# Slot shares behind the first unit's gate products, routing ahead of chunk splits, and constant products on TensorE

**Profiler page.** How to read it: one execution, slowest core, us unless ns; L and a number is a source line. 1 busy time by engine, 2 the same in 40 slices (tenths; PEclk the granted TensorE clock), 3 DMA queues, 4 the chain that set the end, 5 groups by cost and what they waited for, 6 DMA issues and landing times.

```text
span 1901.0 us, 22980 instructions
## 1 busy us (share of the span) xinstructions
PE 1659.9 (87%) x8930; PEld 1288.1 (68%) x8970; DVE 1145.1 (60%) x1808; ACT 1029.3 (54%) x1841; POOL 148.9 (8%) x159
## 2 busy tenths in 40 slices
PE   5998788986799994789799998978999889999987
PEld 2776456775477773667678776866878657777866
DVE  1213995345488885685479997436854465355354
ACT  4223224635388884566567774535746546536573
POOL 0000010001100002110002333000010010000000
PEclk8999888998799997899889999997999999999999
DMA  8345688011799997110468882532045304414511
GB/s 327 133 149 203 237 306 352 1 45 45 298 391 422 420 421 269 67 45 1 155 223 326 297 304 111 199 112 88 1 152 190 133 27 176 163 68 176 188 67 44
DMA packets 54427, 348.59 MB, mean 183 GB/s; under 512 B 5681, under 2 KB 5681, under 8 KB 18481
## 3 DMA queue, kind: packets, MB, share of 16 engines
q1 hardware_dynamic: 47840, 322.63, 45.1%
q0 software_dynamic: 6480, 24.51, 3.4%
HBM read 317.75 MB, written 29.36 MB: 183 GB/s over the span
## 4 chain that ended last, share of the span: by engine, by line
PE 62%; DVE 17%; ACT 10%; DMA 5%; issue 3%; POOL 2%; SPq 0%; POOLq 0%; DVEq 0%; ACTq 0%
PE bank L1343 15%; PE bank L1345 14%; PE bank L1344 14%; DMA ring_float<-weights_dram 3%; DVE ring_float32r L2814 2%; DVE Z_float32r L2814 2%; DVE ring_float32r L2311 2%; ACT ring_high L706 2%; PE bank L1573 2%; PE bank L1376 1%; ACT arena_float L841 1%; ACT hT_float L754 1%; DVE hT_float L2519 1%; PE bank L1849 1%; PE bank L1775 1%
## 5 line engine op out<-in xcount | busy, mean ns | idle before, releaser
L2311 DVE TENSOR_TENSOR ring_float32r<-ring_float,ring_high 128x1024 fp32r<-128x1024 f32 x206 | 245.5, 1227 | 320.2 <-ACT ring_high L706 319.9
L706 ACT ACTIVATE ring_high<-ring_float 128x1024 fp32r<-128x1024 f32 x206 | 209.4, 1060 | 275.9 <-DMA ring_float<-weights_dram 273.2
L1343 PE MATMUL bank<-ring_high,x_float32r 128*128 128x512 f32 x608 | 242.0, 398 | 7.6 <-DVE mix_float32r L2350 4.3
L1344 PE MATMUL bank<-ring_float32r,x_float32r 128*128 128x512 f32 x608 | 238.8, 393 | 0.0
L1345 PE MATMUL bank<-ring_high,mix_float32r 128*128 128x512 f32 x576 | 226.3, 393 | 0.0
L2814 DVE TENSOR_TENSOR Z_float32r<-Z_float,arena_float32r 128x1024 fp32r<-128x1024 f32 x126 | 161.9, 1329 | 13.4 <-ACT arena_float32r L861 13.0
L1343 PE MATMUL bank<-ring_high,arena_float32r 128*128 128x512 f32 (+1 forms) x404 | 155.7, 386 | 15.5 <-DVE arena_float32r L2340 6.4
L2814 DVE TENSOR_TENSOR ring_float32r<-ring_float,ring_high 128x1024 fp32r<-128x1024 f32 x122 | 157.2, 1335 | 11.7 <-ACT ring_high L861 11.5
L1345 PE MATMUL bank<-ring_high,arena_float32r 128*128 128x512 f32 (+1 forms) x404 | 152.6, 378 | 0.0
L1344 PE MATMUL bank<-ring_float32r,arena_float32r 128*128 128x512 f32 (+1 forms) x404 | 152.5, 378 | 0.0
L1343 PEld LDWEIGHTS bank<-ring_high,x_float32r 128*128 128x128 f32 x608 | 114.1, 188 | 41.8 <-issue 6.6
(11 more groups left out here) (417 smaller groups left out, 3266.7 us busy)
## 6 DMA issues: line engine op xcount, KB each, us to landing
ring_float<-weights_dram SPq DMA_DIRECT2D x216, 1024.0 KB, 4.9
Z_float<-weights_dram SPq DMA_DIRECT2D x63, 1024.0 KB, 7.1
sent<-post_row SPq DMA_DIRECT2D x1, 11776.0 KB, 37.1
Z_float<-sent SPq DMA_DIRECT2D x23, 512.0 KB, 9.0
made<-mix_float POOLq DMA_DIRECT2D x23, 512.0 KB, 7.9
post_row<-norm_post_dram POOLq DMA_DIRECT2D x4, 512.0 KB, 4.4
small<-small_dram SPq DMA_DIRECT2D x1, 1072.0 KB, 10.1
x_float<-x_dram SPq DMA_DIRECT2D x1, 1024.0 KB, 5.7
```

The costliest lines, as they stand in the source:

```text
L706: nc.scalar.activation(ring_high[:, slot, half], ring[:, slot, half], ACT.Copy).then_inc(high_ready, 1)
L1343: nc.tensor.matmul(out, left[0], right[0], start=start, stop=False)
L1344: nc.tensor.matmul(out, left[0], right[1], start=False, stop=False)
L2311: ve.tensor_tensor(ring_low[:, slot, half], ring[:, slot, half], ring_high[:, slot, half], ALU.subtract).then_inc(low_ready, 1)
```

**Old kernel.**

- time, median of 3: 1904.12 us (1902.32 to 1906.14)
- profiled execution, its time: 1902.76 us
- profiled execution, its span: 1901.0 us
- TensorE busy: 1659.9 us, 87%
- VectorE (DVE) busy: 1145.1 us, 60%
- ScalarE (ACT) busy: 1029.3 us, 54%
- chain that ended last: PE 62%, DVE 17%, ACT 10%, DMA 5%

**Task.**

```python
def hier_moe(h, wg, bg, we, be, w_gate, w_up, w_down):
    g_logits = h @ wg + bg                      # 4 groups
    g_idx = argmax(g_logits)                    # one group for a token
    e_sel = (h @ we + be)[group g_idx]          # 4 experts of that group
    top_p, top_i = top_k(softmax(e_sel), 2)
    combine = one_hot(g_idx) * softmax(g_logits)[g_idx] * (top_p / sum(top_p) at top_i)
    for g in range(4):
        hid = silu(h @ w_gate[g]) * (h @ w_up[g]) * combine[:, g]
        out = out + hid @ w_down[g]
```

**Change tried.** It has four parts. In layer 0 VectorE routes before it splits two expert chunks, and ScalarE does the exponentials and the gate rows before its half of those splits. In layer 1 the share products follow the gate and up products of unit 0, and VectorE's copy of the shares moves accordingly. The high part of picked rows is made by ScalarE, after it has scaled both halves, where VectorE made it. Constant bf16 products (`keep_active`) on data that is not used are added in three places of TensorE's program.

```diff
 # ScalarE, grouped_experts, rows_out(j)
                         m.then_inc(gx_raw, 1)
+                    for h in range(2):
+                        half = slice(h * 512, (h + 1) * 512)
+                        act.wait_ge(gx_raw, 2 * j + h + 1)
+                        nc.scalar.activation(xT_high[j % 2][:, half], group_raw[:, half], ACT.Copy).then_inc(gx_high, 1)
 # ScalarE, first_layer, i == 0
                     logits_out(NT)
+                    route_exps(0)
+                    gate_row_copies(NT)
+                    whole["gates2", 0] = A.drains
                     chunk_high(STREAM["experts0"][0] + 1)
                     chunk_high(STREAM["experts0"][0] + 2)
-                    gate_row_copies(NT)
-                    whole["gates2", 0] = A.drains
-                    route_exps(0)
                     sparse_experts()
 # TensorE, grouped_experts
+                keep_active(bank[0], 5)
                 pick_rows(0)
-                shares(route[:, 480:480 + LT * EPG].rearrange("p (t e) -> p t e", t=LT))
+                keep_active(bank[0], 3)
                 for u in range(UNITS + 1):
...
                     if u < UNITS:
                         gate_up(u, 1)
+                    if u == 0:
+                        shares(route[:, 480:480 + LT * EPG].rearrange("p (t e) -> p t e", t=LT))
 # TensorE, first_layer (both layers)
                 project("first", T, [(T, 512)] * 2)
+                keep_active(bank[6], 20)
                 seen.next(normed_ready, T)
                 transposes(mix, T)
 # VectorE, grouped_experts
                 def rows_split(j):
...
-                        dve.wait_ge(gx_raw, 2 * j + h + 1)
-                        then(ve.tensor_copy(xT_high[j % 2][:, half], group_raw[:, half]))
+                        dve.wait_ge(gx_high, 2 * j + h + 1)
                         ve.tensor_tensor(xT_low[j % 2][:, half], group_raw[:, half], xT_high[j % 2][:, half],
                                          ALU.subtract).then_inc(gx_low, 1)
...
                 chunk_of_tile_low(UNIT_OF["up0", 1], 1)
-                then(ve.tensor_copy(slot_share, vbank()[:, 0:UNITS]), v_free)
                 for u in range(UNITS + 1):
...
                         chunk_of_tile_low(UNIT_OF["up1", u + 1], 1)
+                    if u == 0:
+                        then(ve.tensor_copy(slot_share, vbank()[:, 0:UNITS]), v_free)
 # VectorE, first_layer, i == 0
                     tokens(T)
-                    chunks_low(STREAM["experts0"][0] + 1, SLOTS - 1)
                     for _ in routing(0, T):
                         pass
                     spots = placing(T)
+                    chunks_low(STREAM["experts0"][0] + 1, SLOTS - 1)
                     place_weights(T, *spots)
```

More of the change, by code:

```diff
@@ L467, in build_program @@
         slots_marked, shares_ready = sem("slots_marked"), sem("shares_ready")
-        gx_full, gx_raw, gx_low = sem("gx_full"), sem("gx_raw"), sem("gx_low")
+        gx_full, gx_raw, gx_high, gx_low = sem("gx_full"), sem("gx_raw"), sem("gx_high"), sem("gx_low")
         unit_used, unit_silu, unit_hid = sem("unit_used"), sem("unit_silu"), sem("unit_hid")
```

**Outcome.** The kernel needs nearly the same time, 0.36% less.

| | before | after |
|---|---|---|
| time, median of 20 | 1904.01 us | 1896.68 us (1892.1 to 1902.63) |
| ratio to before | | 0.9964 (95% interval 0.9954 to 0.9975) |
| profiled execution, span | 1901.0 us | 1898.7 us |
| TensorE busy | 1659.9 us | 1671.5 us |
| VectorE / ScalarE busy | 1145.1 / 1029.3 us | 1140.4 / 1035.3 us |

A forecast was written before the change was run, and what follows sets the result against it. The prediction took each stage's wait for a serial chain, while the weight slots are full, to set the end. Its terms, -4.4 - 5 - 1.5 + 3 = -7.9 us, gave 1896 us, between 1889 and 1901.5.

The forecast's parts named there:

- Layer 1's earlier start: Layer 1's first unit: products begin about 7 us earlier, at about 950.5; some returns through share products and ScalarE's high parts; -5 us.
- Layer 0 routes before it splits chunks: Layer 0, VectorE: with routing first, places, scatter, reload and first tile come some 4.4 us earlier; -4.4 us.
- the splits fit into the time in which rows are scattered: Layer 0, VectorE: the two chunk splits, 4.63 us, moved behind routing, fit into the time of the row scatters.
- the start is kept through the experts: Layer 0's experts: they release slots, and so start transfers, earlier by as much as the first tile comes; -4.4 us.
- ScalarE's copies in place of VectorE's casts: Row split of four later tiles: two serial ScalarE copies replace casts, next chunk about 0.8 us later per tile; +3 us.
- The constant products: Layer 1, TensorE: they fill 2.21 us before the picked rows, whose 32 products took 5.44 us; better clock may give 1.5 us.

**Why the forecast came out as it did.**

The forecast was 1896 us against 1904.12 us; measured were 1896.68 against 1904.01 us. The main cause of the gain is that TensorE no longer waits for the share products in front of layer 1's first unit. It had waited 5.80 us for VectorE to finish the shares and then spent 4.43 us on them, though the rows of the unit had been split by then. With this move alone the kernel took 1893.88 us (ratio 0.9961, 0.9947 to 0.9976); with the whole change but the shares in their old place it took 1902.53 us (0.9993, 0.9979 to 1.0007), and the same wait, of 5.81 us, was back. Point by point:

- **Layer 1's earlier start**, forecast as -5 us net of what the moved products give back. The mechanism was right, the size too small. The unit was expected to start 7 us sooner, once both halves of its rows are split; with the move alone it starts on the first half, 9.8 us sooner behind the normalization (25.0 instead of 34.8 us), and layer 1 from its normalization to the end of its experts went from 244.1 to 234.1 us. Some 2 us of this were expected to come back through the share products. They take 2.29 us behind the gate products, on full clock, instead of 4.43 us, but from the unit's first product to tile 1 it is 31.0 us with them against 31.1 us in the kernel before: there the first products ran at a granted clock of 0.50, and in this execution at 1.00, which is partly luck of the execution.
- **Layer 0 routes before it splits chunks**, forecast as -4.4 us kept to the end. Half right. The places of the rows came 4.6 us sooner after the layer's normalization, but the first tile's rows only 3.0 us. The step that failed is "the splits fit into the time in which rows are scattered": they fit in time but not beside the scatters, two of which went from 0.99 and 0.95 to 1.85 and 1.93 us. With the splits held until the rows had landed, all eight took 0.95 to 1.10 us. From the logits on TensorE to the first tile's rows it is 30.0 to 30.1 us in five traces with the new order and these splits, and 32.9 us in the two without: 2.8 us in place of 4.4 us. That the start is kept through the experts is seen with layer 0's order alone: 231.2 us from the first to the last turn of rows, as before. In the trace of the whole change it was 232.7 us, so half of its 3.0 us was lost there, for a cause that isn't shown. In the time, layer 0's order alone showed -0.4 us (-3.4 to +2.7), which settles nothing.
- **ScalarE's copies in place of VectorE's casts**, forecast as +3 us over four later tiles, 0.8 us each. Right in mechanism and per tile: the two copies take 1.16 us (estimated were 0.55 us each), the next chunk comes 0.85 us later behind the rows, and from tile 1 to the end of the experts layer 1 takes 3.3 us longer in every kernel that has the copies. But the copies also stand in front of unit 0, where the split waits for both halves; with the casts put back the stretch was 5.0 us shorter in the trace (233.5 against 238.6 us), while the time, 1894.23 us (0.9955, 0.9939 to 0.997), shows 1.7 us between ratios whose intervals overlap.
- **The constant products**, forecast as -1.5 us from the picked rows' clock. The 32 products of the picked rows went from 5.44 to 3.84 us, 1.6 us. Without all constants the kernel took 1898.95 us (0.9986, 0.9971 to 1.0001), and layer 1 from its normalization to the end of its experts was 3.4 us longer. But with the casts back on VectorE these products took 4.69 us in spite of the constants, and that kernel's layer 1 was only 0.6 us shorter than that of the kernel with the shares moved alone, which has no constants (233.5 against 234.1 us). So 1.5 us lies within what the traces show, and how much it is in the mean stays open.
- **The sum.** By the traces, layer 0 gives -3.0 us up to its first tile (-1.5 us at the end of its experts) and layer 1 -5.5 us, -8.5 us (-7.0 us) in all, against the -6.9 us (-8.8 to -4.8) of the ratio. The forecast of -7.9 us had layer 0 too large by at least 1.4 us and layer 1 too small by 2.0 us. These errors cancelled in part, so that the total came close is in part luck.

**What to carry to other kernels.**

On an engine that works in program order, put a product that waits for a long serial chain behind the products whose inputs are ready, as late as its first reader allows; here twenty tiny products in the wrong place cost 7.4 us (4.6 to 10.1), by the kernel in which they alone were moved. Work moved into a gap must also be looked at for whom it shares the gap with, and for whether it lengthens a serial hand-over: here two copies on a half-idle engine, one behind the other in a chain, cost 0.85 us per tile more than the casts that they took from the busy one. A change of several parts is best priced by undoing each one and by reading the same stretch in every trace, as single parts of 1 to 3 us vanish in the scatter of whole times.

**What the runs showed of the hardware.**

VectorE's subtractions of two SBUF tiles (128x1024) slowed GpSimd here while it issued indirect DMAs, each a scatter of 128 rows. The second and third issue took 1.85 and 1.92 to 1.93 us beside the subtractions, in five traces, and 0.95 to 0.99 us without them, in the same places of the program; the first issue, which began together with the subtractions, took 1.10 us either way. With the subtractions held back in the changed kernel, no issue took over 1.10 us. VectorE's own subtractions took 4.67 us for four beside the scatters and 4.63 us for four before, so the delay fell on GpSimd.

The Trainium skill, in "SBUF — State Buffer", section "Who interferes with whom", says that a VectorE instruction with two SBUF inputs contends with a GpSimd instruction that reads SBUF. The traces agree for the second and third issue (1.85 and 1.93 us), whose row indices lie in SBUF, and show no delay for the first. The same section of the Trainium skill reports a probe in which a two-input operation did not stall a DMA, and infers as the reason that the generation of descriptors needs the write side. Here the issue of a scatter took nearly twice as long, and the measurement decides; which part of the issue waited, the read of the indices or the writing of descriptors, isn't shown.
